# Down-projection weights cast from DRAM to DRAM, and new orders of work for the first phases, in a two-layer hybrid decoder trunk

### What does this kernel compute?

```python
# x: (32, 2048, 1024) float32; two layers; all weights come as float32
for i in range(2):
    hn = rms_norm(h, mix_norm[i])
    if i == 0:
        z = hn @ a_w_in + a_b_in                     # (B, S, 1792): q, k, v, GLU input
        attn = sliding_window_attention(q, k, v, a_sinks)      # window 128, 8 heads of 64
        conv = conformer_conv(c, a_conv_w, ...)      # GLU, causal depthwise conv of 31, LayerNorm, silu
        h = h + concat([attn, conv]) @ a_w_out
    else:
        z = hn @ c_w_in                              # (B, S, 1536): pool input, u, v
        pool = multiscale_pool(...)                  # causal means over 2/4/8/16
        sgu = chunked_spatial_gating(...)            # chunks of 128
        h = h + concat([pool, sgu]) @ c_w_out
    hn = rms_norm(h, ffn_norm[i])
    h = h + (silu(hn @ w_gate[i]) * (hn @ w_up[i])) @ w_down[i]    # 1024 -> 2816 -> 1024
return rms_norm(h, final_norm)
```

### What does the change do?

The six down slabs of each layer are no longer cast into ring slots. POOL casts them from the float32 weights in DRAM straight into dscr (new token cd, `cast_down`): those of layer 0 ahead of phase 0, behind the first five gate/up casts, and those of layer 1 spread over phase 1. In phases 0 and 2 the down slabs are then loaded from dscr by SP, as in later phases. They need no store from SBUF any more; readers of dscr wait for the six casts. In the first mixer, POOL does not wait for the constants (dv_c0) before everything, the second cast waits for the first x to land, and the casts 2 and 3 and the load of the second x tile stand behind POOL's four first powers (pa). ORDER_A0 is new throughout, with the gains wg and the stores kF of a slab standing earlier in it; ORDER_C0 takes in cd and moves some late tokens.

```diff
@@ ORDER_A0 (phases 0 and 2), its beginning
-q.0 sr.0 gz ca.0 ca.1 ca.2 sr.1 sv.0 pf.0 q.1 sr.2 sv.1 pf.1 sr.3 sv.2 pf.2 q.2 xq.0 sv.3 pf.3 xq.1 q.3 xq.2 k xq.3
-LM.0 v xk ga.0 xv LM.1 gg.0 xa.0 S.0 xg.0 wg.0 g.0 sm.0 gl.0 ga.1 th.0 mx.0 gg.1 xa.1 st.0 ex.0 S.1 LM.2 u.0 ey.0 xg.1
-ga.2 pn.0 kF.0 g.1 tt.0 gl.1 gg.2 th.1 xa.2 st.1 wg.1 u.1 xg.2 gl.2 g.2 LF.0 tt.1 ga.3 th.2 st.2 gg.3 xa.3 u.2 xg.3
-LM.3 sm.1 gl.3 tp.0 kF.1 g.3 xt.0 tt.2 sh.0 mx.1 wg.2 u.3 th.3 st.3 ex.1 tr.0 tt.3 LF.1 S.2 g.4 fi.0 xs.0 ey.1 sm.2
...
+wg.0 q.0 sr.0 ca.0 ca.1 ca.2 sr.1 q.1 sr.2 sr.3 wg.1 kF.0 q.2 xq.0 xq.1 q.3 xq.2 sv.0 sv.1 kF.1 sv.2 pf.0 sv.3 gz pf.1
+k xq.3 LM.0 pf.2 pf.3 v xk ga.0 xv LM.1 gg.0 xa.0 S.0 xg.0 g.0 sm.0 gl.0 ga.1 th.0 mx.0 gg.1 xa.1 st.0 ex.0 S.1 LM.2
+u.0 ey.0 xg.1 ga.2 pn.0 g.1 tt.0 gl.1 gg.2 th.1 xa.2 st.1 u.1 xg.2 gl.2 g.2 LF.0 wg.2 ga.3 th.2 tt.1 kF.2 gg.3 xa.3
+st.2 u.2 xg.3 LM.3 sm.1 gl.3 tp.0 g.3 xt.0 tt.2 sh.0 mx.1 u.3 th.3 st.3 ex.1 tr.0 wg.3 LF.1 S.2 g.4 xs.0 ey.1 sh.1 u.4
+tt.3 kF.3 th.4 pn.1 P.0 g.5 xo.0 st.4 tt.4 c.0 th.5 sm.2 sh.2 st.5 tp.1 LM.4 u.5 mx.2 xt.1 g.6 fi.0 LF.2 ex.2 wg.4
...
@@ ORDER_C0 (phase 1), from its middle
-tt.10 px.3 u.11 th.11 g.12 LF.7 LF.8 u.12 th.12 st.11 pt.3 tt.11 st.12 g.13 tt.12 ds.3 u.13 th.13 st.13 g.14 fi.2 LF.9
-tt.13 sto.2 u.14 th.14 lx.2 fi.3 st.14 o.0 sto.3 lx.3 tt.14 LF.10 px.4 o.1 o.2 o.3 ro.0 pt.4 g.15 kM.4 LM.3 ro.1 so.0
...
+tt.10 px.3 u.11 th.11 g.12 LF.7 LF.8 u.12 th.12 st.11 pt.3 cd.0 tt.11 st.12 g.13 tt.12 ds.3 u.13 th.13 st.13 g.14 fi.2
+LF.9 cd.1 tt.13 sto.2 u.14 th.14 lx.2 fi.3 st.14 o.0 sto.3 cd.2 tt.14 LF.10 lx.3 px.4 o.1 o.2 o.3 ro.0 pt.4 g.15 kM.4
+LM.3 ro.1 so.0 ro.2 so.1 u.15 ro.3 so.2 so.3 o.4 LF.11 cd.3 th.15 st.15 o.5 tt.15 ro.4 o.6 so.4 ro.5 s2.0 so.5 p2.0
+o.7 ro.6 nf.0 s2.1 p2.1 so.6 g.16 ro.7 LM.4 nf.1 s2.2 p2.2 u.16 so.7 th.16 s2.3 p2.3 g.17 st.16 cd.4 tt.16 px.5 u.17
+th.17 g.18 LF.12 cd.5 LF.13 u.18 th.18 st.17 pt.5 tt.17 st.18 g.19 tt.18 u.19 th.19 st.19 g.20 tt.19 LF.14 u.20 th.20
...
@@ ORDER_0 (first mixer)
-fc.0 fc.1 fc.2 fc.3 fx.1 sa.0 gz ca.0 ca.1 ca.2 sa.1 sx.0 pa.0 sa.2 sx.1 pa.1 sa.3 sx.2 pa.2 ns.0 sx.3 pa.3 ns.1 tn.0
+fc.0 fc.1 sa.0 gz ca.0 ca.1 ca.2 sa.1 sx.0 pa.0 sa.2 sx.1 pa.1 sa.3 sx.2 pa.2 ns.0 sx.3 pa.3 fc.2 fc.3 fx.1 ns.1 tn.0
...
-c.1 f0.2 sm.6 mx.6 tr.2 xs.2 xc.1 ex.6 S.7 ey.6 P.2 c.2 f0.3 xo.2 xc.2 tp.3 xt.3 pn.5 c.3 f0.4 sm.7 mx.7 tr.3 xs.3
+c.1 f0.2 sm.6 mx.6 tr.2 xs.2 xc.1 ex.6 S.7 ey.6 P.2 c.2 f0.3 xo.2 xc.2 tp.3 xt.3 pn.5 c.3 f0.4 cd.0 cd.1 cd.2 cd.3
+cd.4 cd.5 sm.7 mx.7 tr.3 xs.3 xc.3 ex.7 la.0 ey.7 la.1 pq.0 P.3 l2.0 pq.1 xo.3 la.2 l2.1 pq.2 la.3 tp.4 l2.2 pq.3 xt.4
...
@@ which slabs are cast into the ring
-        seqF += [(key, n in (0, n_of[(0, 1)])) for key in slabs_ffn(n)]
+        seqF += [(key, n in (0, n_of[(0, 1)]) and key[0][:2] == "gu") for key in slabs_ffn(n)]
@@ POOL
+            def cast_down(l, j):
+
+                key = ("dn%d" % l, j)
+                o, i = cast_in(key, down_part(l, j // 3, j % 3 * 8, slab_width(key) // 512))
+                e.dma_start(out=o, in_=i).then_inc(sem["caD%d" % l], 16)
...
                 def rsqrt_x(b):
+                    if t == 0 and b == 0:
+                        e.wait_ge(sem["dv_c0"], 1)
                     e.wait_ge(sem["dv_sx"], 4 * t + b + 1)
...
             def first_cast(k):
 
-                if k == 2:
+                if k == 1:
+                    e.wait_ge(sem["in_x"], 64)
+                elif k == 2:
                     e.wait_ge(sem["caM"][0], 16)
...
-            e.wait_ge(sem["dv_c0"], 1)
-            walk(ORDER_0, mixer_steps(0, "A", 0) | early(mixer_steps(1, *mixer[1])) | {"fc": first_cast, "fx": first_x, "f0": cast_F})
+            walk(ORDER_0, mixer_steps(0, "A", 0) | early(mixer_steps(1, *mixer[1])) | {"fc": first_cast, "fx": first_x, "f0": cast_F,
+                                  "cd": lambda k: cast_down(0, k)})
...
+                if n == 1:
+                    steps["cd"] = lambda k: cast_down(1, k)
@@ SP: the store of down slabs is gone, and their readers wait for the casts
-                if key[0][:2] == "dn":
-                    o = down_part(int(key[0][2]), key[1] // 3, key[1] % 3 * 8, w // 512)
...
                 if j == 0:
-                    for q0 in (seenF[("dn%d" % l, i)][0] for i in range(6)):
-                        e.wait_ge(sem["wsF"][q0 % RF], 16 * (storesF[q0] + 1))
+                    e.wait_ge(sem["caD%d" % l], 16 * 6)
...
-                if seenF[key][1] == q:
+                if key[0][:2] == "dn" and q0 == q:
+                    e.wait_ge(sem["caD" + key[0][2]], 16 * 6)
+                elif key[0][:2] == "gu" and seenF[key][1] == q:
                     e.wait_ge(sem["wsF"][q0 % RF], 16 * (storesF[q0] + 1))
```

More of the change, by code:

```diff
@@ L24 @@
 JT = 5
+JW = 5
 NPH = 4
@@ L67 @@
 ORDER_A0 = """
-q.0 sr.0 gz ca.0 ca.1 ca.2 sr.1 sv.0 pf.0 q.1 sr.2 sv.1 pf.1 sr.3 sv.2 pf.2 q.2 xq.0 sv.3 pf.3 xq.1 q.3 xq.2 k xq.3
-LM.0 v xk ga.0 xv LM.1 gg.0 xa.0 S.0 xg.0 wg.0 g.0 sm.0 gl.0 ga.1 th.0 mx.0 gg.1 xa.1 st.0 ex.0 S.1 LM.2 u.0 ey.0 xg.1
-ga.2 pn.0 kF.0 g.1 tt.0 gl.1 gg.2 th.1 xa.2 st.1 wg.1 u.1 xg.2 gl.2 g.2 LF.0 tt.1 ga.3 th.2 st.2 gg.3 xa.3 u.2 xg.3
-LM.3 sm.1 gl.3 tp.0 kF.1 g.3 xt.0 tt.2 sh.0 mx.1 wg.2 u.3 th.3 st.3 ex.1 tr.0 tt.3 LF.1 S.2 g.4 fi.0 xs.0 ey.1 sm.2
-sto.0 sh.1 u.4 th.4 mx.2 P.0 kF.2 lx.0 g.5 xo.0 st.4 ex.2 tt.4 pn.1 S.3 th.5 c.0 ey.2 sh.2 st.5 sm.3 wg.3 u.5 LM.4
@@ L73 @@
[L73 to L82, removed]
@@ L83 @@
-kF.16 xs.7 sq.3 P.7 rs.4 d.5 xo.7 o.0 rs.5 o.1 ro.0 so.0 o.2 ro.1 so.1 o.3 ro.2 so.2 o.4 ro.3 LM.9 so.3 o.5 ro.4 so.4
-o.6 ro.5 s2.0 so.5 p2.0 o.7 ro.6 nf.0 s2.1 p2.1 so.6 d.6 tf.0 ro.7 LM.10 nf.1 s2.2 p2.2 so.7 tf.1 s2.3 p2.3 gf.0 nf.2
-d.7 rs.6 tf.2 gf.1 nf.3 rs.7 LF.14 LF.15 LF.16 tf.3 gf.2 gf.3
+wg.0 q.0 sr.0 ca.0 ca.1 ca.2 sr.1 q.1 sr.2 sr.3 wg.1 kF.0 q.2 xq.0 xq.1 q.3 xq.2 sv.0 sv.1 kF.1 sv.2 pf.0 sv.3 gz pf.1
+k xq.3 LM.0 pf.2 pf.3 v xk ga.0 xv LM.1 gg.0 xa.0 S.0 xg.0 g.0 sm.0 gl.0 ga.1 th.0 mx.0 gg.1 xa.1 st.0 ex.0 S.1 LM.2
@@ new lines @@
+u.0 ey.0 xg.1 ga.2 pn.0 g.1 tt.0 gl.1 gg.2 th.1 xa.2 st.1 u.1 xg.2 gl.2 g.2 LF.0 wg.2 ga.3 th.2 tt.1 kF.2 gg.3 xa.3
+st.2 u.2 xg.3 LM.3 sm.1 gl.3 tp.0 g.3 xt.0 tt.2 sh.0 mx.1 u.3 th.3 st.3 ex.1 tr.0 wg.3 LF.1 S.2 g.4 xs.0 ey.1 sh.1 u.4
+tt.3 kF.3 th.4 pn.1 P.0 g.5 xo.0 st.4 tt.4 c.0 th.5 sm.2 sh.2 st.5 tp.1 LM.4 u.5 mx.2 xt.1 g.6 fi.0 LF.2 ex.2 wg.4
+sto.0 ey.2 tr.1 lx.0 S.3 sh.3 u.6 xs.1 th.6 tt.5 g.7 kF.4 st.6 tt.6 u.7 pn.2 th.7 P.1 LF.3 wg.5 g.8 xo.1 u.8 th.8 st.7
+kF.5 tt.7 tp.2 xt.2 st.8 g.9 tt.8 sm.3 u.9 th.9 mx.3 tr.2 LF.4 g.10 xs.2 wg.6 ex.3 S.4 th.10 u.10 ey.3 st.9 kF.6 P.2
@@ new lines @@
+tt.9 xo.2 st.10 g.11 tt.10 pn.3 u.11 th.11 st.11 g.12 LF.5 wg.7 u.12 th.12 tt.11 tp.3 kF.7 g.13 xt.3 st.12 tt.12 u.13
+sm.4 th.13 st.13 tr.3 LF.6 wg.8 g.14 xs.3 u.14 th.14 tt.13 kF.8 st.14 P.3 S.5 tt.14 xo.3 g.15 mx.4 u.15 th.15 sm.5
+ex.4 st.15 g.16 LF.7 wg.9 ey.4 u.16 th.16 tt.15 S.6 kF.9 st.16 g.17 tt.16 pn.4 u.17 th.17 st.17 g.18 LF.8 wg.10 u.18
+th.18 tt.17 tp.4 kF.10 g.19 xt.4 st.18 tt.18 mx.5 u.19 th.19 st.19 tr.4 ex.5 LF.9 g.20 tt.19 sm.6 xs.4 u.20 ey.5 mx.6
+g.21 th.20 pn.5 ex.6 P.4 th.21 S.7 st.20 xo.4 u.21 ey.6 tt.20 st.21 sm.7 LF.10 d.0 tt.21 pn.6 mx.7 tp.5 xc.0 d.1 ex.7
@@ new lines @@
+rs.0 fi.1 xt.5 ey.7 fi.2 sto.1 lx.1 sq.0 pn.7 sto.2 lx.2 tr.5 c.1 xs.5 rs.1 fi.3 sq.1 d.2 LM.5 xc.1 sto.3 lx.3 P.5
+rs.2 c.2 xo.5 sq.2 d.3 xc.2 LM.6 tp.6 rs.3 LF.11 LF.12 c.3 LF.13 xt.6 sq.3 d.4 xc.3 LM.7 LM.8 la.0 la.1 pq.0 l2.0 pq.1
+la.2 tr.6 l2.1 d.5 pq.2 xs.6 rs.4 l2.2 la.3 pq.3 l2.3 P.6 rs.5 d.6 xo.6 tp.7 rs.6 l3.0 xt.7 d.7 xl.0 tr.7 rs.7 LF.14
+LF.15 l3.1 LF.16 xs.7 xl.1 P.7 xo.7 o.0 o.1 ro.0 so.0 o.2 ro.1 so.1 o.3 ro.2 so.2 o.4 ro.3 LM.9 so.3 o.5 ro.4 so.4 o.6
+ro.5 s2.0 so.5 p2.0 o.7 ro.6 nf.0 s2.1 p2.1 so.6 tf.0 ro.7 LM.10 nf.1 s2.2 p2.2 so.7 tf.1 s2.3 p2.3 gf.0 nf.2 tf.2
@@ L86 @@
+gf.1 nf.3 tf.3 gf.2 gf.3
 """
@@ L114 @@
 ds.1 u.8 th.8 ds.2 pw.3 sg.3 xw.3 g.9 st.8 LF.5 tt.8 px.2 u.9 th.9 g.10 LF.6 u.10 th.10 st.9 pt.2 tt.9 st.10 g.11
-tt.10 px.3 u.11 th.11 g.12 LF.7 LF.8 u.12 th.12 st.11 pt.3 tt.11 st.12 g.13 tt.12 ds.3 u.13 th.13 st.13 g.14 fi.2 LF.9
-tt.13 sto.2 u.14 th.14 lx.2 fi.3 st.14 o.0 sto.3 lx.3 tt.14 LF.10 px.4 o.1 o.2 o.3 ro.0 pt.4 g.15 kM.4 LM.3 ro.1 so.0
[L117 to L122, removed]
+tt.10 px.3 u.11 th.11 g.12 LF.7 LF.8 u.12 th.12 st.11 pt.3 cd.0 tt.11 st.12 g.13 tt.12 ds.3 u.13 th.13 st.13 g.14 fi.2
[3 more added lines that the diff above has]
+th.17 g.18 LF.12 cd.5 LF.13 u.18 th.18 st.17 pt.5 tt.17 st.18 g.19 tt.18 u.19 th.19 st.19 g.20 tt.19 LF.14 u.20 th.20
+st.20 g.21 tt.20 u.21 th.21 st.21 tt.21 tf.0 tf.1 d.0 LF.15 LF.16 d.1 rs.0 sq.0 gf.0 nf.2 gf.1 nf.3 tf.2 d.2 rs.1 tf.3
+sq.1 d.3 rs.2 sq.2 gf.2 gf.3 Esa.0 Esa.1 Esx.0 Epa.0 d.4 rs.3 LF.17 LF.18 Esa.2 LF.19 Esx.1 Epa.1 Esa.3 Esx.2 Epa.2
+Ens.0 Esx.3 Epa.3 Ens.1 Etn.0 d.5 rs.4 sq.3 Etn.1 d.6 rs.5 Egn.0 Ens.2 d.7 rs.6 Egn.1 Ens.3 Etn.2 Etn.3 rs.7 LF.20
+LF.21 LF.22 Egn.2 Egn.3
 """
@@ L168 @@
```

(17 more changed lines are left out.)

### Where does the old version spend its time?

The page is one execution under the profiler, slowest core; times in us unless marked ns, Lnnn a source line. Parts: engine busy times, 40 slices in busy tenths (PEclk is TensorE's granted clock), DMA queues, the critical chain, the costliest instruction groups (busy, mean ns, idle before and its releaser), DMA issues.

```text
span 5298.6 us, 84188 instructions; the slowest of 8 cores (5265.6 to 5298.6 us)
## 1 busy us (share of the span) xinstructions
PE 5065.4 (96%) x26734; PEld 2386.3 (45%) x26946; DVE 2815.5 (53%) x5230; ACT 1894.3 (36%) x4073; POOL 775.5 (15%) x1100
## 2 busy tenths in 40 slices
PE   4779989999999999999999999999999999999999
PEld 2334434444444444444444444444444444444444
DVE  5545445654656455465645546455554645545444
ACT  2422323333333433333343333334333433333231
POOL 1101100111111111111111111111111111111101
PEclk8889999999999999999999999999999999999999
DMA  8698897776777777777777766777777677777655
GB/s 197 154 201 235 202 222 248 222 246 214 228 221 224 234 216 236 224 214 224 236 226 222 239 224 201 230 231 232 226 235 229 194 235 224 239 219 232 208 160 207
DMA packets 547809, 1167.52 MB, mean 220 GB/s; under 512 B 362673, under 2 KB 368689, under 8 KB 449842
## 3 DMA queue, kind: packets, MB, share of 16 engines
q1 hardware_dynamic: 507554, 1076.63, 65.3%
q0 software_dynamic: 39824, 85.48, 8.2%
HBM read 1019.89 MB, written 95.42 MB: 210 GB/s over the span
## 4 chain that ended last, share of the span: by engine, by line
PE 85%; DMA 7%; DVE 3%; SPq 2%; issue 2%; ACT 1%; POOL 0%; DVEq 0%; ACTq 0%; POOLq 0%
PE psum L589 84%; DMA ringF<-tscr 2%; DMA hnTM<-arena 1%; DMA ringF<-wsrc 1%; SPq L1967 1%; DVE ringF L1237 1%; DMA tscr<-ringF 1%; ACT arena L1003 1%; ACT hnr L1003 0%; DVE small L1434 0%; SPq L1854 0%; DVE ringF L1233 0%; PE psum L864 0%; DMA wscr<-ringF 0%; DMA G<-arena 0%
## 5 line engine op out<-in xcount | busy, mean ns | idle before, releaser
L589 PE MATMUL psum<-hnTF,ringF 128*128 128x512 bf16 x11264 | 2526.9, 381 | 56.4 <-DVE ringF L1237 43.5
L589 PEld LDWEIGHTS psum<-hnTF,ringF 128*128 128x128 bf16 x11264 | 1082.3, 98 | 1355.3 <-issue 124.6
L1003 ACT ACTIVATE th<-psum 128x512 f32<-128x512 f32 x762 | 453.2, 595 | 1576.8 <-PE psum L589 1559.9
L589 PE MATMUL psum<-ringF,actb 128*128 128x512 bf16 x4240 | 953.8, 380 | 35.0 <-DMA ringF<-wsrc 19.0
L1241 DVE SCALAR_TENSOR_TENSOR th<-th,psum 128x512 f32<-128x512 f32 x704 | 483.3, 687 | 584.6 <-ACT th L1003 581.7
L589 PEld LDWEIGHTS psum<-ringF,actb 128*128 128x128 bf16 x4356 | 423.4, 98 | 541.2 <-issue 46.4
L1003 ACT ACTIVATE junk<-h 128x512 bf16<-128x512 f32 x512 | 321.1, 627 | 799.1 <-POOL h L1704 315.6
L1233 DVE TENSOR_TENSOR actb<-psum,th 128x512 bf16<-128x512 f32 x704 | 486.0, 690 | 199.2 <-PE psum L589 177.3
L589 PE MATMUL psum<-hnTM,ringM 128*128 128x512 bf16 x2144 | 487.4, 383 | 12.1 <-DVE ringM L1237 10.9
L1704 POOL TENSOR_TENSOR h<-h,th 128x512 f32<-128x512 f32 x232 | 294.7, 1286 | 1028.7 <-ACT th L1003 787.5
L1241 DVE SCALAR_TENSOR_TENSOR h<-psum,h 128x512 f32<-128x512 f32 x314 | 211.7, 690 | 433.1 <-PE psum L589 400.2
(11 more groups left out here) (121 smaller groups left out, 3807.1 us busy)
## 6 DMA issues: line engine op xcount, KB each, us to landing
ringF<-wscr SPq DMA_DIRECT2D x330, 1024.0 KB, 6.9
ringM<-wscr SPq DMA_DIRECT2D x210, 1024.0 KB, 6.0
ringF<-dscr SPq DMA_DIRECT2D x91, 1024.0 KB, 6.5
ringF<-tscr SPq DMA_DIRECT2D x87, 1024.0 KB, 5.8
out<-h SPq DMA_DIRECT2D x64, 512.0 KB, 5.5
ringF<-wsrc POOLq DMA_DIRECT2D x31, 1024.0 KB, 20.0
h<-x POOLq DMA_DIRECT2D x60, 512.0 KB, 6.2
wscr<-ringF SPq DMA_DIRECT2D x27, 1024.0 KB, 11.5
```

What stands on the lines that cost most here:

```text
L589: return e.matmul(o, lhsT=lhsT, rhs=rhs, start=start, stop=stop)
L1003: return e.activation(out=o, in_=in_, func=func, **kw)
```

### What were the times without the change?

| quantity | value |
|---|---|
| median of 3 runs | 5301.31 us (5297.44 to 5329.75) |
| profiled execution: own time | 5300.16 us |
| profiled execution: span, slowest core | 5298.6 us |
| spans of the 8 cores | 5265.6 to 5298.6 us |
| TensorE (PE) busy | 5065.4 us, 96% of the span |
| VectorE (DVE) busy | 2815.5 us, 53% |
| ScalarE (ACT) busy | 1894.3 us, 36% |
| GpSimd (POOL) busy | 775.5 us, 15% |
| chain that ended last, by engine | PE 85%, DMA 7%, DVE 3%, SP queue 2%, issue 2% |
| cast of an FFN slab, issue to landing (median) | 20.0 us |
| store of an FFN slab (median) | 11.5 us |

### What did the forecast say?

TensorE, busy 3777.30 of 3800 us from 1200 to 5000 us, was taken as the bound, leaving gains only in the first 830 us. 12 + 15 + 15 + 8 - 3 = 47 us off 5301 gave 5254 us, range 5215 to 5298.

### Did it help?

New time over old: 1.0056, so slower.

The changed kernel is slower: 1.0056 times the time before, with a 95% interval of 1.0036 to 1.0077, about 30 us. Executions in which one half of the chip ran at a lower clock are left out of all ratios. The profiled execution took 5337.6 us.

What follows compares the result with a forecast made beforehand.

Steps and rivals of the forecast that it cites:

- the term for layer 1's casts: Phase 1: traffic of layer 1's casts, together with the descriptors of layer 0's six, costs perhaps 3 us.
- The start: First mixer: first cast goes out at once, powers need only constants and statistics, about 14 us earlier; 12 us counted.
- Layer 0's casts: Ahead of phase 0: six casts fall about where DMA share was only 0.11, so should cost little; descriptors within 3 us.
- gains: Phases 0 and 2: earlier gains save about 15 of the 43.5 us TensorE waited for DVE's work on ring slabs.
- casts: Phases 0 and 2: down slabs loaded from a bfloat16 copy save about 15 of 19.0 us of waits.
- clock: Phases 0 and 2: fewer TensorE stalls raise its granted clock, 0.83 to 0.79 where it stalled; 8 us back.
- the long stretch from 1200 to 5000 us: TensorE busy 3777.30 of 3800 us at full clock there; the change leaves it as it is.
- The other side that the prediction named: Casts delay POOL's powers, phase 1's casts crowd out loads, new order holds engines up: about 5325 us; over 1% slower 0.07.

### Why was the prediction wrong?

The prediction was about 47 us faster; the kernel became 0.56% slower, about 30 us.

**The main cause: the DRAM-to-DRAM casts of layer 1's down weights stand in phase 1.** Added alone to the kernel before, into a buffer that nothing reads, those six casts made it 1.0104 times as slow (1.0075 to 1.0134), 55 us. With them cast into the ring in phase 2 again, as before, and all else of the change kept, the kernel took 0.9979 of the time before (0.9956 to 1.0002). Three of the casts lost TensorE half of the time that six did (20 instead of 40 us of work between 450 and 600 us on one core). With the changed kernel's late tokens of phase 1 put back into their old order the time stayed up (1.0078), and with each cast held back until TensorE had got to its place, so that no four started together, it did too (1.0057, with a wide interval of 1.0006 to 1.0109).

**The step that failed is the term for layer 1's casts.** The prediction put their traffic in phase 1 at perhaps 3 us, together with the descriptors of layer 0's, gave no reason for it and read no row of that phase. Measured by weight loads (one stands for about 0.19 us), they cost some 50 us there. Before the change TensorE hardly waited in phase 1 (5 us from 450 to 600 us on core 3), but the DMA engines had a share of 0.79 over it and 0.95 in its middle, because the phase also loads blocks, forms their sums and stores them. That leaves some 31 of the 150 us free on the 16 DMA engines, and the six casts take about 45 us of all of them (an estimate from the share that POOL's queue took when the same six were issued at once in a later, quieter phase). With the casts, from 440 to 600 us on this core, POOL's queue took 37.3% of all engines' time instead of 20.5%, a store of sums on the chain took 36.2 us and loads of down blocks 12.2 and 22.5 us, and TensorE fell to 110.0 us of work in 150 at a granted clock of 0.83 instead of 145.0 at 0.98. Much of the wait reached TensorE through DVE: on core 0 DVE waited 43.1 us for the down blocks that it sums, where it had waited 7.8, and TensorE 22.6 us for DVE's products behind them. The Trainium skill, "DMA: Bandwidth & Descriptors", section "Issuing engines are not separate DMA queues", says that queues of different engines share the same 16 DMA engines and interleave there; by that rule the casts had to stretch SP's loads and stores, and the traces agree, with the 36.2 us beside a median of 7.4 us for such stores before.

**Phase 2 paid back, but not enough.** Its casts and their stores were gone, and from 600 to 840 us the changed kernel made up 112 weight loads on core 3, some 21 us, and 68 on core 0, some 13 us. That is less than the move had cost: against the kernel with layer 1 back in the ring it was 272 weight loads behind at 600 us and still 148 at 840 us, on core 3.

**The start was mis-sized.** It was expected 14 us earlier, with 12 us kept. POOL's powers for the first normalisation did come without waiting for a cast, but the transposes started only 5.4 us earlier, as the constants, which everything still waits for, landed at 19.8 us instead of 13.1. The first cast, now issued at 1.6 us, was under way with them; that it delayed them is read from the trace, and no run changes only this. The waits of POOL were counted out, and the new overlap of transfers was not counted in. Of the 5.4 us, 3.2 were left at the first mixer's last transposes (172.0 against 175.2 us).

**Layer 0's casts were not free either.** They do fall where the DMA engines had been idle (share 0.11, now 1.01 from 160 to 200 us). But the next mixer's weight loads stand in the same stretch: their median to landing between 140 and 240 us went from 5.2 to 17.7 us, and TensorE waited 8.1 us for one on core 3. This took back part of what the vanished waits for casts and gains gave (12.4 and 22.9 us from 200 to 450 us on that core).

**The terms for gains, casts and clock came out smaller.** Gains and casts were to give 15 us each. TensorE's direct waits for both did go, 62.5 us on core 0, but others took their place, and the sum of all of its waits in phases 0 and 2 (200 to 450 and 600 to 840 us) fell only from 77.2 to 60.6 us, by 17 us instead of 30. Part of the cast waits came back through DVE: it now reaches a slab's gain before the cast has landed, waits up to 10.9 us for it, and the next gated product comes late (waits for these products: 8.6 us of TensorE's time in phase 0 and 9.8 in phase 2). The clock was to give 8 us. On core 3 it rose in phase 2 (0.93 to 0.97 from 600 to 800 us), stayed in phase 0 (0.91 and 0.90 from 200 to 450 us) and fell in phase 1 (0.98 to 0.83). By 450 us the change was ahead by some 12 us in all, where the prediction had the start and half of the rest by then, some 31 us.

**What held.** TensorE no longer waits directly for gains or casts into the ring, and the long stretch from 1200 to 5000 us stays as it was. The other side that the prediction named, phase 1's casts crowding out loads, is what happened, though not its part about POOL's own powers: POOL's powers came late, but 84 us of that was its wait for DVE. Slower by over 1% was given 0.07, and a change of under 1% either way, into which this one falls, 0.51; the sum of terms gave that side no weight.

**Left open.** How much of the loss in phase 1 is bytes and how much is a few urgent transfers is not separated there. Nor was it tried to spread the six more widely, or to put the gains of the new order back. The same six added at once at the head of phase 8, where TensorE otherwise runs without gaps and a quarter of the DMA engines' time is free, made the kernel 1.0092 times as slow; there they took about 45 us of all engines (an estimate), more than was free while they ran. One added cast in each of phases 8 to 13 fits the free share, and still cost 7 to 8 us in every second phase on core 3, where DMA transposes landed in up to 17.6 us instead of 7.7. So the free share alone does not say what a large transfer costs.

### What carries over to other kernels?

Work moved off the waiting engine's path still needs room where it lands: before moving a transfer ahead of its use, read the DMA share and the landing times of the stretch that receives it, and not TensorE's waits there. A free share is no proof of room either; look for just-in-time transfers (transposes, gathers, the last store before a slot comes free) within the time that the moved one takes to land, and count each as a possible wait. A token's place in an in-order engine's table fixes its time only if something before it makes that engine wait: here four casts with other engines' tokens between them were issued within 3 us. And a token moved earlier can make its engine wait for a transfer that had landed by the old place, and hold up what stands behind it.

### What did the runs show of the hardware that was not expected?

- A single cast of 0.75 or 1 MB from DRAM to DRAM took 19.8 to 26.6 us to land in a stretch with a DMA share of about 0.75, and beside it the longest of four DMA transposes from another queue took 17.6 us instead of 7.7, while their median went from 6.1 to 6.7 us. The Trainium skill, "DMA: Bandwidth & Descriptors", section "Queues, rings and completion order", has each DMA engine take turns between its queues packet by packet; the longest transpose, at about twice its time beside one cast, agrees with that, and the median shows next to none of it.
- Six such casts issued together landed in up to 78.3 us, and the 32 KB gathers behind them in POOL's own queue in 37.0 us (median), where they had taken 5.2.
- The six casts, 5.5 MB of bfloat16, took about 45 us of all 16 DMA engines, some 8 us for a MB (an estimate from the shares of POOL's queue, 31.3% and 1.5% of 150 us). In the same stretch SP's queue took 60.4% of it for 25.1 MB, 3.6 us for a MB.
- With a 1 MB cast issued at 1.6 us the constants, issued at about 3.9 us, took 15.9 us to land instead of 9.7.
